# The last tile, the final norm and the stores of a decoder step, taken in two token parts

**Profiler page.** How to read it: one execution, slowest core, us unless ns; L and a number is a source line. 1 busy time by engine, 2 the same in 40 slices (tenths; PEclk the granted TensorE clock), 3 DMA queues, 4 the chain that set the end, 5 groups by cost and what they waited for, 6 DMA issues and landing times.

```text
span 1553.8 us, 31850 instructions
## 1 busy us (share of the span) xinstructions
PE 1480.1 (95%) x11449; PEld 1411.2 (91%) x11449; DVE 739.7 (48%) x1205; ACT 592.0 (38%) x1076; POOL 334.8 (22%) x390
## 2 busy tenths in 40 slices
PE   5999999699998999999999998799999999999997
PEld 5977787689887999999999997699999999999997
DVE  3875556455554543422344555954444433344332
ACT  6445555556643333211333334243343311233222
POOL 0258678334200022100122231000012100122000
PEclk9999999899999999999999998999999999999998
DMA  7124332533323222232223756222223322222221
GB/s 182 25 52 129 107 97 88 150 107 93 103 74 105 82 82 81 85 89 83 70 84 90 224 130 189 115 61 83 81 69 87 88 81 81 82 81 81 82 68 62
DMA packets 248928, 147.75 MB, mean 95 GB/s; under 512 B 46159, under 2 KB 243254, under 8 KB 247830
## 3 DMA queue, kind: packets, MB, share of 16 engines
q1 hardware_dynamic: 242506, 138.94, 31.2%
q0 software_dynamic: 5664, 6.67, 1.7%
q10 hardware_dynamic: 684, 1.18, 0.2%
HBM read 128.48 MB, written 18.26 MB: 94 GB/s over the span
## 4 chain that ended last, share of the span: by engine, by line
PE 88%; DVE 4%; SPq 2%; ACT 2%; issue 2%; DMA 1%; ACTq 0%; DVEq 0%
PE bank L898 64%; PE bank L818 6%; PE bank L1223 3%; PE bank L1027 3%; PE bank L1188 3%; PE bank L965 2%; PE bank L986 1%; PE bank L1016 1%; PE bank L1035 1%; SPq L498 1%; DVE tmpa L2515 1%; DVE arena L2542 1%; DVE sq L2515 1%; SPq L411 0%; DVE rstd L1974 0%
## 5 line engine op out<-in xcount | busy, mean ns | idle before, releaser
L898 PE MATMUL bank<-arena_parts,wR 128*128 128x288 f32 x4224 | 566.0, 296 | 4.2 <-ACT arena_parts L1549 3.7
L898 PEld LDWEIGHTS bank<-arena_parts,wR 128*128 128x128 f32 x4224 | 562.9, 188 | 5.2 <-issue 4.9
L898 PE MATMUL bank<-side_parts,wR 128*128 128x288 f32 x3360 | 447.3, 295 | 1.1 <-DVE tmpa L2587 1.1
L898 PEld LDWEIGHTS bank<-side_parts,wR 128*128 128x128 f32 x3360 | 445.5, 188 | 1.5 <-issue 1.3
L1995 DVE TENSOR_TENSOR wR<-wraw,wR 128x1024 fp32r<-128x1024 f32 x159 | 232.8, 1464 | 239.4 <-ACT wR L1533 238.0
L783 POOL TENSOR_TENSOR arena_parts<-sq,arena_parts 128x576 f32 x64 | 91.6, 1431 | 729.9 <-ACT arena_parts L1805 729.9
L1533 ACT ACTIVATE wR<-wraw 128x1024 fp32r<-128x1024 f32 x159 | 167.0, 1050 | 202.0 <-PE bank L898 187.6
L1470 ACT ACTIVATE arena<-bank 128x256 f32<-128x256 f32 (+8 forms) x211 | 87.1, 436 | 94.8 <-PE bank L986 45.7
L1802 ACT ACTIVATE tmpa<-bank 128x576 f32<-128x576 f32 x64 | 41.7, 651 | 195.5 <-PE bank L898 195.5
L2438 DVE TENSOR_TENSOR sq<-tmpa 128x576 f32<-128x576 f32 x64 | 48.5, 759 | 127.2 <-ACT tmpa L1802 127.2
L2366 DVE TENSOR_TENSOR kpR<-bank,rstd 128x576 f32<-128x576 f32 x32 | 24.2, 757 | 127.9 <-PE bank L898 127.9
(11 more groups left out here) (309 smaller groups left out, 1538.5 us busy)
## 6 DMA issues: line engine op xcount, KB each, us to landing
wraw<-in_mlp_w SPq DMA_DIRECT2D x128, 512.0 KB, 4.0
side<-in_cache_ckv SPq DMA_DIRECT2D x128, 128.0 KB, 2.2
wraw<-in_ssm_w_glu SPq DMA_DIRECT2D x16, 512.0 KB, 3.9
s_state_to_out<-side SPq DMA_DIRECT2D x16, 256.0 KB, 2.5
s_in_to_state<-yblk SPq DMA_DIRECT2D x8, 512.0 KB, 3.4
s_in_to_out<-side SPq DMA_DIRECT2D x64, 64.0 KB
wraw<-in_mla_w_o SPq DMA_DIRECT2D x8, 512.0 KB, 5.6
side<-s_in_to_state SPq DMA_DIRECT2D x2, 2048.0 KB, 10.6
```

Source lines behind the costliest of these rows:

```text
L898: return pe.matmul(bank[:, a, 0:HALF], wR[:, s, wp, k, :], tokens(k, xp)[:, a * HALF:(a + 1) * HALF], start=(first and j == 0), stop=(last ...
```

**Old kernel.**

| | before |
|---|---|
| time, median of 3 runs | 1559.41 us (1559.41 to 1560.58) |
| profiled execution: its time, its span | 1555.44 us, 1553.8 us |
| PE, PEld, DVE, ACT, POOL busy | 95%, 91%, 48%, 38%, 22% |
| last product of the last block ends | 1538.85 us |
| ScalarE's gain on the last tile in the chain of waits | 1540.46 us, 0.78 us |
| rows of tokens begin to be scaled | 1544.89 us |
| last instruction of the engines (issue of the samples' store) | 1546.99 us |
| PE's granted clock, 1538.8 to 1541.2, 1541.2 to 1544.1, 1544.1 to 1547.1 us | 1.00, 0.61, 0.50 |
| moved by DMA from 1544 us to the end | 2.36 MB |

**Reference program.**

```python
def _rmsnorm(x, g):
    xf = x.astype(jnp.float32)
    y = xf * lax.rsqrt(jnp.mean(xf * xf, axis=-1, keepdims=True) + EPS)
    return (y * g.astype(jnp.float32)).astype(x.dtype)

def _mlp(h, w1, w2):
    z = jax.nn.relu(h @ w1)
    return (z * z) @ w2
...
        xp = xp + _mlp(_rmsnorm(xp, norm_mlp[i]), mlp_w1[i], mlp_w2[i])
        xs = xs + _mlp(_rmsnorm(xs, norm_mlp[i]), mlp_w1[i], mlp_w2[i])
    y_prompt = _rmsnorm(xp, norm_final)
    y_sample = _rmsnorm(xs, norm_final)
```

**Modification.** Tile 7 of the last down projection, the final norm and the stores are taken in two parts. Half way through the second group of 24 products of the last block, PE stops for the first part's sums and transposes. `residual`, gain and square of tile 7 are made for 288 tokens at a time. The first part's rows (tokens 0 to 255) are scaled by DVE (0 to 127) and ACT (128 to 255) and stored; then the same code makes tokens 256 to 511 and the samples.

```diff
+ROWS = ((0, 1), (2, 3, BLK))
...
-            for j in (0, 1, BLK):
-                sp.wait_ge(fin_y, {0: 1, 1: 2, BLK: 3}[j])
+            for j in (0, 2, BLK):
+                sp.wait_ge(fin_y, {0: 1, 2: 2, BLK: 3}[j])
...
                     for a in range(2):
                         for j in range(len(steps)):
+                            if between is not None and a == 1 and j == len(steps) // 2:
+                                between()
                             ins = one(j, a)
+                        if between is not None and a == 0:
+                            ins.then_inc(blk_done, 1)
...
+            def rows_done_of(part):
+
+                token_sums(acc, part, True, False)
+                tokens_down(KT - 1, part, ROWS[part])
+                pe.wait_ge(sq_ready, Q_END + part)
+                token_sums(sq[:, 1, :], part, False, True).then_inc(ss_done, 1)
+
+            def first_rows():
+
+                pe.wait_ge(sq_used, Q_END - 1)
+                pe.wait_ge(tile_free, T_OUT - 1)
+                rows_done_of(0)
...
             mlp(1)
-            pe.wait_ge(sq_used, Q_END - 1)
-            pe.wait_ge(tile_free, T_OUT - 1)
-            token_sums(acc, True, False)
-            tokens_down(KT - 1)
-            pe.wait_ge(sq_ready, Q_END)
-            token_sums(sq[:, 1, :], False, True).then_inc(ss_done, 1)
+            rows_done_of(1)
...
+                            if final and it * 2 + j == KT - 1:
+                                tokens_down(KT - 2)
+                                for part in range(2):
+                                    last_tile(part)
+                                    rows_out(part)
...
+            def last_tile(part):
+
+                cols = slice(part * HALF, part * HALF + HALF)
+                act.wait_ge(tile_free, T_OUT + part)
+                if part == 0:
+                    act.wait_ge(fin_t, KT - 2)
+                act.activation(gained[:, 1, cols], xT[:, KT - 1, cols], ACT.Identity,
+                               scale=vecs[:, V_FIN + KT - 1:V_FIN + KT]).then_inc(fin_x, 1)
+                act.wait_ge(sq_used, Q_END - 2)
+                act.activation(sq[:, 1, cols], xT[:, KT - 1, cols], ACT.Square).then_inc(sq_ready, 1)
+
+            def rows_out(part):
+
+                act.wait_ge(fin_t, KT + part)
+                lo = 2 * part
+                ins = copy(ynat[:, lo:lo + 2, (KT - 1) * P:KT * P],
+                           bank45[:, 1, lo * P:(lo + 2) * P].rearrange("p (t n) -> p t n", t=2))
+                if part == 1:
+                    ins = copy(ynat[0:NS, BLK, (KT - 1) * P:KT * P], bank7[0:NS, 0:P])
+                ins.then_inc(fin_sb, 1)
+                act.wait_ge(var_ready, 4 + part)
+                ins = act.activation(stat[:, lo:lo + 2], stat[:, lo:lo + 2], ACT.Sqrt)
+                if part == 1:
+                    ins = act.activation(stat[0:NS, BLK:BLK + 1], stat[0:NS, BLK:BLK + 1], ACT.Sqrt)
+                ins.then_inc(rstd_ready, 1)
+                act.wait_ge(rstd_ready, 4 + part)
+                act.wait_ge(fin_sb, KT + part)
+                act.activation(ynat[:, lo + 1, :], ynat[:, lo + 1, :], ACT.Copy, scale=stat[:, lo + 1:lo + 2])\
+                    .then_inc(fin_ya, 1)
+                act.wait_ge(fin_ya, part + 1)
+                act.dma_start(O["y_prompt"][0, (lo + 1) * P:(lo + 2) * P, :], ynat[:, lo + 1, :]).then_inc(y_out, 16)
...
+            def last_tile(part, j, k):
+
+                cols = slice(part * HALF, part * HALF + HALF)
+                dve.wait_ge(blk_done, B_END + part)
+                tt(scaled[:, cols], pair[(T_OUT - 1) % 2][:, part, 0:HALF], rstd[:, cols], ALU.mult).then_inc(part_add, 1)
+                dve.wait_ge(part_add, k + part + 1)
+                tt(xT[:, KT - 1, cols], xT[:, KT - 1, cols], scaled[:, cols], ALU.add).then_inc(tile_free, 1)
...
+                dve.tensor_scalar(ynat[:, lo, :], ynat[:, lo, :], stat[:, lo:lo + 1], None, ALU.mult).then_inc(fin_y, 1)
```

More of the change, by code:

```diff
@@ L884, in sum_squares, with block_mm @@
                 ins.then_inc(ss_done, 1)
-            def block_mm(n, bank, tokens, first, last, s=None, new=None):
+            def block_mm(n, bank, tokens, first, last, s=None, new=None, between=None):
                 s = n % CUT if s is None else s
@@ L1329, in down @@
                                      lambda k, xp, c=s % 2: zR[:, 8 * c + k, xp, :],
-                                     s % 2 == 0, s % 2 == 1, (n0 + s) % CUT)
+                                     s % 2 == 0, s % 2 == 1, (n0 + s) % CUT,
+                                     between=first_rows if (i, half, s) == (1, 1, 3) and it == 3 else None)
                             if (i, half) == (1, 1) and s % 2 == 0 and 2 * it + s // 2 >= 1:
@@ L1339, in mlp, with tokens_down, token_sums @@
                             down(it)
-            def tokens_down(t):
-                pe.wait_ge(fin_x, t + 1)
+            def tokens_down(t, part=0, blocks=range(BLK + 1)):
+                pe.wait_ge(fin_x, t + part + 1)
                 if t >= 2:
[L1345 to L1348, removed]
+                    pe.wait_ge(fin_sb, t - 1 if part == 0 else KT)
+                for j in blocks:
+                    if j < BLK:
+                        ins = transpose(bank45[:, t % 2, j * P:(j + 1) * P], gained[:, t % 2, j * P:(j + 1) * P])
+                    else:
+                        ins = transpose([bank6, bank7][t % 2][0:NS, 0:P], gained[:, t % 2, SEQ:N])
+                ins.then_inc(fin_t, 1)
+            def token_sums(src, part, first, last):
+                for j in ROWS[part]:
+                    n = P if j < BLK else NS
+                    ins = pe.matmul(bank23[0:n, part, j:j + 1], src[:, j * P:j * P + n], ones[:, 0:1],
+                                    start=first and j == ROWS[part][0], stop=last and j == ROWS[part][-1],
+                                    skip_group_check=True)
+                return ins
+            def rows_done_of(part):
[7 more added lines that the diff above has]
+                rows_done_of(0)
             mlp(0)
@@ L1447, in _ @@
                              new=R_GLU if s == 0 else None)
[L1448 to L1453, removed]
-            mlp(1)
-            pe.wait_ge(sq_used, Q_END - 1)
-            pe.wait_ge(tile_free, T_OUT - 1)
-            token_sums(acc, True, False)
-            tokens_down(KT - 1)
-            pe.wait_ge(sq_ready, Q_END)
-            token_sums(sq[:, 1, :], False, True).then_inc(ss_done, 1)
+            mlp(1)
+            rows_done_of(1)
         @block.scalar
@@ L1821, in down @@
                                 cut_block(n + 1, (n0 + 2 * j + c + 1) % RAW, (n0 + 2 * j + c + 1) % CUT)
-                            if half == 1:
+                            if final and it * 2 + j == KT - 1:
[3 more added lines that the diff above has]
+                                    rows_out(part)
+                            elif half == 1:
                                 act.wait_ge(tile_free, it * 2 + (t0 + j + 1))
@@ L1928, in _ @@
             mlp(1)
[L1929 to L1939, removed]
         @block.vector
@@ L2368, in residual_scaled, with rows_out @@
                 tt(x, x, scaled, ALU.add).then_inc(tile_free, 1)
+            def last_tile(part, j, k):
[4 more added lines that the diff above has]
+                tt(xT[:, KT - 1, cols], xT[:, KT - 1, cols], scaled[:, cols], ALU.add).then_inc(tile_free, 1)
+            def rows_out(part):
+                lo = 2 * part
+                dve.wait_ge(ss_done, 6 + part)
+                own(dve.tensor_scalar(stat[:, lo:lo + 2], bank23[:, part, lo:lo + 2], 1.0 / D, EPS, ALU.mult, ALU.add))
+                if part == 1:
+                    own(dve.tensor_scalar(stat[0:NS, BLK:BLK + 1], bank23[0:NS, 1, BLK:BLK + 1], 1.0 / D, EPS,
+                                          ALU.mult, ALU.add))
+                settle()
+                ins = dve.reciprocal(stat[:, lo:lo + 2], stat[:, lo:lo + 2])
+                if part == 1:
+                    own(ins)
+                    ins = dve.reciprocal(stat[0:NS, BLK:BLK + 1], stat[0:NS, BLK:BLK + 1])
+                ins.then_inc(var_ready, 1)
+                dve.wait_ge(rstd_ready, 4 + part)
+                dve.wait_ge(fin_sb, KT + part)
+                dve.tensor_scalar(ynat[:, lo, :], ynat[:, lo, :], stat[:, lo:lo + 1], None, ALU.mult).then_inc(fin_y, 1)
+                if part == 1:
+                    dve.tensor_scalar(ynat[0:NS, BLK, :], ynat[0:NS, BLK, :], stat[0:NS, BLK:BLK + 1], None, ALU.mult)\
+                        .then_inc(fin_y, 1)
             temps = tmpa.rearrange("p a n -> p (a n)")
@@ L2456, in down @@
                                     state_turns(it * 4 + 2 * j + c)
+                            if isinstance(it, int) and i == 1 and it * 2 + j == KT - 1:
+                                for part in range(2):
+                                    last_tile(part, j, 16 * i + 8 * half + KT - 1)
```

(4 more changed lines are left out.)

**Forecast.** TensorE was taken to bound the kernel until 1538.85 us, then a serial tail ending in bandwidth-bound stores. Earlier scaling (0.9 us) plus fewer late stores (2.6) gain 3.5 us, giving 1556.0 us, range 1554.7 to 1557.9.

**Effect.** About level: a run takes 0.29% less time than it did.

| | before | after |
|---|---|---|
| time, median | 1558.9 us (9 runs) | 1552.8 us (1551.58 to 1555.84, 9 runs) |
| ratio to before, 95% interval | | 0.9971 (0.9962 to 0.998) |
| profiled execution: its time, its span | 1555.44, 1553.8 us | 1554.02, 1552.4 us |
| start of the last block's 48 products | 1532.48 us | 1535.03 us |
| from there to the end of its products | 6.4 us | 7.4 us |

By the ratio the change makes the kernel faster by 0.29%, 4.5 us, with 3.1 to 5.9 us as the interval; the two medians lie 6.1 us apart. The spans of the two profiled executions differ by 1.4 us only, but that number mixes two things. Counted from the start of the last block, the point from which the change can act, the end is 3.9 to 4.0 us shorter. All that lies ahead of that point took 2.55 us longer in the profiled execution of the changed kernel; the experiments come back to this.

A forecast was written before the change was run, and what follows sets the result against it.

The forecast's parts named there:

- The stores are bound by bandwidth, so 1.05 MB less to store is 2.6 us.: Final stores: 1.05 MB goes early, leaving 1.31 MB to store at 400 GB/s, 2.6 us less.
- The last block ends about 1.1 us later.: Last block: added sums (0.23 us each) and transposes (0.11 us each) end it near 1540.0 us, without a long wait.
- ScalarE is busy with its first scaling and store until just before the second part needs it.: Tail: ScalarE scales and issues its first store (0.7 us) until about 1541; second part's gain ends near 1541.4.
- The second part's chain makes its scaling begin 0.9 us earlier.: Second part: halved DVE steps, transposes, sums and 0.85 us for statistics and root; scaling begins at about 1544.0 us.
- the three last sums: Second part, before its scaling: three sums take 1.1 us instead of 1.88 us.
- The other terms: Second part: halved DVE steps and gain 0.4 us each, three transposes 0.5 us, statistics and root 0.85 us.
- The strongest way to the other side: Last block and ScalarE: waits of 3 us each start scaling 5 us later, about 1561 us; no separate chance given.
- The 3.5 us: Whole tail: total gain, 0.9 us from earlier scaling plus 2.6 us from fewer late stores.

**Why the prediction was near on the gain and wrong about the time.**

The main cause of the measured outcome: the stores of the final rows were bound by bandwidth at the very end of the kernel, and the change moves 1.05 of their 2.36 MB ahead of the second part's norm, by making the sums, root and scaling of those rows while TensorE still makes products. From the last scaling to the end the kernel takes 6.3 us instead of 8.9. With every store held back to the end this went back to 9.1 us, and the whole end, from the start of the last block (the last 48 products of TensorE), from 17.4 to 20.2 us, out of 21.3 before the change. The other 1.36 us of the 4.0 come from a shorter chain between the last block's start and the last scaling, 11.05 us instead of 12.4. About 0.9 of these are TensorE's clock, which did not fall to half before its last sums were done: the kernel before, with only its pause ahead of the last transposes filled by products whose results are not used, began its scaling 11.5 us after the block's start. The other 0.5 us is an estimate, the difference of 11.5 and 11.05, and belongs to the smaller steps of the second part less the 1.07 us that the interruption adds to the block.

Point by point:

- *The stores are bound by bandwidth, so 1.05 MB less to store is 2.6 us.* Right: 8.9 less 6.3 us is 2.6. Both bursts run at about 400 GB/s (399 from 1543.0 to 1545.6 us), as the one burst did (404 from 1547 to 1551 us). The Trainium skill's "DMA: Bandwidth & Descriptors", in "Where 436 GB/s comes from", puts the ceiling of the ports at 435.2 GB/s; the trace agrees in so far as the full slices of both bursts stay below it, at 375 to 432 GB/s (before the change, slices of 468 and 334 alternate). The same section says that the HBM side, at about 358 GB/s, binds transfers between HBM and SBUF; the stores here, from one core, ran faster than that, and the measurement decides.
- *The last block ends about 1.1 us later.* Right: 7.44 instead of 6.37 us, with no wait of TensorE for the first part's squares, which were ready at 1540.09 us and needed at 1540.40. When the same sums were put behind the last product, the block was back at 6.4 us but the end took 1.9 us more, because the first part's scaling then stood in VectorE's way and TensorE's clock had fallen.
- *ScalarE is busy with its first scaling and store until just before the second part needs it.* Right: free at 1542.97, needed at 1543.48 us.
- *The second part's chain makes its scaling begin 0.9 us earlier.* Too small: 1.36 us. The mis-sized term is the three last sums, reckoned at 1.1 us and measured at 0.61. The reckoning scaled five sums in 1.88 us down to three, and missed that those five ran at half clock. (The other terms nearly cancel: as written they end at 1543.85 us and were rounded up to 1544.0, while the two steps of VectorE and the gain took 1.55 us instead of 1.4.) Before, TensorE stood idle for 1.46 us ahead of the last transposes, and the granted clock fell to 0.50 (1.2 GHz) near 1541.8 us, 0.5 us after TensorE had taken up the transposes and before the sums. After, it stood idle for 1.07 us and the clock was still 1.00 (2.4 GHz) when the sums ended. With that pause filled by ten products whose results are not used, in the kernel before, the five sums took 1.08 us and the end 20.4 instead of 21.3 us, so the clock was worth 0.9 us there. That the shorter pause is what kept the clock up in the changed kernel is likely but not shown: in three profiled executions with this tail (two of the changed kernel, one with its stores held back) the clock fell too, 1.4, 2.6 and 2.7 us after the last sum, when it cost nothing, and the kernel before was profiled once. The Trainium skill's "Advanced Engine Details and Errata", in "Clock Domains", says that the array's clock is gated to 1.2 GHz when idle; the granted clock here fell to that level, though in the kernel before only once TensorE was at work again behind the pause.
- *The strongest way to the other side, waits in the last block and on ScalarE that delay the second scaling by 5 us, ending at 1561 us,* did not happen: no such wait stands in the chain.
- *The time, 1556.0 us, range 1554.7 to 1557.9 us.* Wrong: 1552.8 us. The step that failed is the starting point. The 3.5 us were taken off 1559.41 us, the median of three runs that lay 1.2 us apart, and the range took too little scatter. In 28 further runs the kernel before had a median of 1557.5 us and lay anywhere from 1554.0 to 1560.1; its profiled execution of 1555.44 us, 4 us under the median of three, was a sign of that in advance. From 1557.5 us the same sum gives 1554.0, and with the measured 4.0 us it gives 1553.5. The remaining 0.7 us are within the interval of the ratio (0.9962 to 0.998, 3.1 to 5.9 us). The nine runs of the kernel before that were timed with the changed one had a median of 1558.9 us, and from there the measured 4.0 us would give 1554.9; so how the miss divides between a high starting point and scatter depends on which runs are taken. The mis-sized gain (3.5 instead of 4.0 us) is the smaller part of it either way.

Where the scatter lies can be read from six profiled executions of five programs that are the same ahead of their end, with ScalarE's 159 copies of weight blocks as marks. The attention stage, up to the ninth copy, took 474.7 to 477.6 us from the first, the stretch with the S5 stage 177.2 to 178.8 us, and the 451 us behind it agreed within 0.15 us. The start of the last block came between 1532.5 and 1535.9 us. The end itself, in the two executions of the changed kernel, agreed within 0.1 us. So the end's gain of 4.0 us is shown, though against one profiled execution of the kernel before; that the medians of the first nine runs of each kernel differ by more, 6.1 us, has no other cause that a trace shows, and an effect of the change ahead of its end can't be excluded: the upper end of the ratio's interval, 5.9 us, leaves room for about 2 us. What sets the scatter in the attention and S5 stages was not looked into.

**What to carry to other kernels.**

Where a kernel ends in stores at full bandwidth, size the gain of an early part by its bytes over the measured rate, and put its work among the last products rather than behind them if its inputs are ready there: that added 1.07 us to the products and still left the end 1.9 us shorter than the same work behind them. Before scaling down a short duration of the tail, look at the granted clock of that stretch. Before giving a narrow range, compare the profiled execution's own time with the median: a gap of 4 us between them shows more scatter than three runs that agree.

**What the runs showed of the hardware.**

In the kernel before, a pause of TensorE of 1.46 us ahead of the last transposes was followed by a fall of the granted clock to 0.50 while it was at work again. A pause of 1.07 us (after the change, in three profiled executions) was not followed by a fall during the work behind it, nor was there one with the pause filled; the fall then came later, when the work was over. It did not come at a fixed distance from the work: 1.4, 2.6 and 2.7 us after the last sum in those three; with the first part's sums put behind the last product the clock fell inside a pause of 2.25 us. Sums over the squares took 0.20 to 0.22 us each at 1.00 (0.61 us for three, 1.08 us for five) and 0.38 us at 0.50 (1.88 us for five). Stores of 2.36 MB by two queues ran at about 400 GB/s, and the span ended 0.7 to 1.0 us after the last slice with data. VectorE's and ScalarE's scalings of a block of rows took about 0.75 and 1.1 us whatever that clock was.
